# Identity turns on TensorE at the entry of each expert stage

### What is the reference?

```python
def grouped_moe(x, router_w, router_bias, w_up, w_down):
    probs = jax.nn.softmax((x @ router_w).astype(jnp.float32), axis=-1)
    ...
    combine = jnp.sum(jax.nn.one_hot(expert_idx, N_EXPERTS, dtype=jnp.float32) * gate[..., None], axis=-2)
    out = jnp.zeros_like(x)
    for e in range(N_EXPERTS):
        h_gate, h_up = jnp.split(x @ w_up[e], 2, axis=-1)
        out = out + combine[..., e:e + 1] * ((jax.nn.silu(h_gate) * h_up) @ w_down[e])
    return out
```

### What does the change do?

In `moe_pe`, behind the wait for `proj_free` and ahead of `turn_x(0)`, TensorE transposes the identity 84 times into bank 7, 128 columns at a time. Nothing reads the result, and the turns wait for no semaphore of their own. It is done once in each of the two expert stages.

```diff
+WARM_TURNS = 84
...
+                for k in range(WARM_TURNS):
+                    pe.transpose(ps[:, 7, k % 4 * P:(k % 4 + 1) * P], ident, ident)
                 turn_x(0)
                 up(0, 0)
                 turn_x(1)
```

### What does the profiler show before the change?

How to read it: one execution, slowest core, us unless ns; L and a number is a source line. 1 busy time by engine, 2 the same in 40 slices (tenths; PEclk the granted TensorE clock), 3 DMA queues, 4 the chain that set the end, 5 groups by cost and what they waited for, 6 DMA issues and landing times.

```text
span 1388.2 us, 16671 instructions
## 1 busy us (share of the span) xinstructions
PE 1138.8 (82%) x5782; PEld 884.3 (64%) x5782; DVE 935.5 (67%) x1088; ACT 695.7 (50%) x747; POOL 257.7 (19%) x261
## 2 busy tenths in 40 slices
PE   6979984599999998279999888788549999999920
PEld 4756674478888886156777555566537888888710
DVE  4366577498888887654333456648648888888844
ACT  4342223378777776322211566622327787877711
POOL 2021031251111122240000100002215111123223
PEclk9988985799999999589999999989569999999965
DMA  9222048269999997742342133324735999999731
GB/s 347 85 88 99 0 182 305 85 223 359 373 369 371 379 378 279 263 129 93 95 154 91 61 106 139 128 89 182 251 133 180 360 375 368 370 374 375 264 152 64
DMA packets 142512, 302.57 MB, mean 218 GB/s; under 512 B 11872, under 2 KB 12032, under 8 KB 142336
## 3 DMA queue, kind: packets, MB, share of 16 engines
q1 hardware_dynamic: 123008, 250.23, 50.4%
q0 software_dynamic: 19168, 51.31, 10.3%
q10 hardware_dynamic: 288, 0.40, 0.1%
HBM read 288.40 MB, written 30.28 MB: 230 GB/s over the span
## 4 chain that ended last, share of the span: by engine, by line
PE 43%; DVE 8%; ACT 2%; issue 2%; DMA 1%; POOL 0%; POOLq 0%; ACTq 0%; DVEq 0%; SPq 0%; PEldq 0%
PE ps L1469 11%; PE ps L1471 10%; PE ps L1470 10%; PE ps L1767 1%; PE ps L1748 1%; DVE x L1256 1%; PE ps L1786 1%; DVE wl L878 1%; PE ps L1673 1%; PE ps L1544 1%; PE ps L1492 1%; ACT kts L823 1%; ACT wh L619 1%; PE ps L1727 1%; DMA xg<-x_rows,gcur 1%
## 5 line engine op out<-in xcount | busy, mean ns | idle before, releaser
L878 DVE TENSOR_TENSOR wl<-raw,wh 128x2048 fp32r<-128x2048 f32 x210 | 481.0, 2314 | 209.6 <-ACT wh L619 206.3
L619 ACT ACTIVATE wh<-raw 128x2048 fp32r<-128x2048 f32 x210 | 398.3, 1914 | 182.4 <-PE ps L1471 123.9
L1469 PE MATMUL ps<-wh,xgTh 128*128 128x512 f32 x512 | 208.8, 408 | 6.7 <-DVE xgTl L1206 5.7
L1471 PE MATMUL ps<-wh,xgTl 128*128 128x512 f32 x512 | 204.1, 399 | 0.0
L1470 PE MATMUL ps<-wl,xgTh 128*128 128x512 f32 x512 | 203.1, 397 | 0.0
L1469 PE MATMUL ps<-wh,xTh 128*128 128x512 f32 x448 | 184.5, 412 | 12.1 <-DVE u L947 9.2
L1471 PE MATMUL ps<-wh,xTl 128*128 128x512 f32 x448 | 179.7, 401 | 0.0
L1470 PE MATMUL ps<-wl,xTh 128*128 128x512 f32 x448 | 179.3, 400 | 0.0
L1469 PEld LDWEIGHTS ps<-wh,xgTh 128*128 128x128 f32 x512 | 97.2, 190 | 35.9 <-DVE wl L878 8.2
L1469 PEld LDWEIGHTS ps<-wh,xTh 128*128 128x128 f32 x448 | 86.6, 193 | 46.0 <-issue 22.2
L1469 PE MATMUL ps<-wh,hTh 128*128 128x512 f32 x256 | 106.0, 414 | 10.0 <-DVE hTl L1217 10.0
(11 more groups left out here) (265 smaller groups left out, 1562.8 us busy)
## 6 DMA issues: line engine op xcount, KB each, us to landing
raw<-in_moe_w_up SPq DMA_DIRECT2D x120, 1024.0 KB, 10.6
raw<-in_moe_w_down SPq DMA_DIRECT2D x62, 1024.0 KB, 11.6
raw<-in_a_w_in SPq DMA_DIRECT2D x8, 1024.0 KB, 20.7
ahead_up<-in_moe_w_up SPq DMA_DIRECT2D x8, 1024.0 KB, 8.8
yl<-y_rows POOLq DMA_DIRECT2D x8, 1024.0 KB, 8.5
raw<-in_cache_k SPq DMA_DIRECT2D x16, 512.0 KB, 4.3
raw<-in_cache_v SPq DMA_DIRECT2D x16, 512.0 KB, 4.7
raw<-in_a_w_out SPq DMA_DIRECT2D x4, 1024.0 KB, 5.1
```

Of the source, the lines that this page charges most:

```text
L619: act.activation(wh[:, slot], src, ACT.Copy).then_inc(high[key], 1)
L878: dve.tensor_tensor(wl[:, slot], src, wh[:, slot].bitcast(F32), ALU.subtract).then_inc(low[key], 1)
L1469: pe.matmul(out, high_, w_high, start=start, stop=False)
L1471: return pe.matmul(out, low_, w_high, start=False, stop=stop)
```

### How fast was the old version?

| What | Value |
|---|---|
| Median of three runs | 1393.69 us (1389.16 to 1394.06) |
| The profiled execution's own time | 1389.97 us |
| Span of the profile | 1388.2 us |
| TensorE matmul busy | 1138.8 us (82%) |
| TensorE weight load busy | 884.3 us (64%) |
| VectorE busy | 935.5 us (67%) |
| ScalarE busy | 695.7 us (50%) |
| GpSimd busy | 257.7 us (19%) |
| Mean granted TensorE clock | 0.902 of full speed |

### What was expected?

TensorE was taken to bound the expert stages. Per layer, 0.9 us and 2.2 us saved, with turns ending 0.5 us after the gather, net 2.6 us; two layers 4 to 5 us, giving 1389.5 us, between 1384.5 and 1395.

### What happened to the run time?

Change in run time: -0.42%.

The change made the kernel faster: 1385.25 us median of 22 runs (1381.35 to 1390.21) beside 1391.53 us of 22 runs of the kernel before (1387.89 to 1396.23). The ratio is 0.9958, 95% interval 0.9945 to 0.9971: 5.8 us, between 4.0 and 7.7 us. A second set of runs, on another occasion, gave 0.9959 (0.9945 to 0.9974).

The account below looks back on a forecast made before the run.

Parts of the forecast that it names:

- TensorE stands idle before the first gathered turns: Layer 0's expert entry: 12.31 us idle; slow clock then costs 0.9 us in eight turns, about 2.2 us in twelve matmuls.
- The turns raise the clock on the way: Identity turns before the gather lands: clock rises after some 5 us, about 23 turns slow and 61 fast.
- The strongest way to the other side: Identity turns don't raise the clock, last until 260 us; each layer starts 6.7 us late: 1407 us; over 0.5% slower, 0.12.
- 84 turns take 11.6 us and end 0.5 us after the gather: Each expert entry: 4.9 us slow plus 6.7 us fast, ending at 253.8 us in layer 0; net gain 2.6 us a layer.
- The gain is kept: After the entries: TensorE is the bound, so most of the 2.6 us a layer is kept.
- A gain of 4 to 5 us: Whole kernel, both layers' entries together: 4 to 5 us, 0.3%, giving 1389.5 us; within 0.5% had chance 0.82.
- what the forecast let go back: After the entries: part of the gain may go back where a weight split comes just in time; no separate size given.

### Why was the prediction right, and where its sizes were off?

The main cause of the measured 5.8 us (between 4.0 and 7.7) is TensorE's clock at the entry of the two expert stages: with the 84 turns the first work there runs at the full clock (granted clock 1.00) and no longer at half of it (0.50). The measure is an entry: the stretch from the last matmuls of routing, which make the row lists, to the second set of eight turns of gathered rows (`turn_x(1)`), behind the first up projection. Without the identity turns, or with only 20 of them, it took 30.4 to 30.8 us in all six entries profiled. With the 84 turns it took 27.4 to 27.5 us in five entries out of six. That is 3.0 us an entry and 6.0 us for two. As many turns of 32x32, which kept the engine busy for 9 us and left the clock at 0.50, gained nothing (ratio 1.0004, 0.9991 to 1.0017).

- *TensorE stands idle before the first gathered turns, and starts them and the up projection at the slow clock: right.* The gap was 12.3 us. With the change the eight gathered turns took 1.09 us in place of 1.94 us, and the up projection's first matmuls started 0.23 us apart in place of 0.43 us. That shortened the two parts of layer 1's entry by 0.9 and 2.0 us; the forecast had 0.9 and 2.2 us a layer.
- *The turns raise the clock on the way: right.* The Trainium skill says in "TensorE: Matmul & The Clock Gate", Part 1: The HAM clock gate, that "the default state is throttled, and activity releases the throttle". The traces agree for full turns (0.50 at first, 1.00 by 248 us). The turns of 32x32, with the engine shown busy for 9.14 of 9.20 us, left it at 0.50.
- *The strongest way to the other side, turns that leave the clock low, so that each layer starts 6.7 us late and the kernel takes 1407 us: did not happen.* All eight entries profiled with 84 full turns, two of them in a kernel with 16 more turns behind the gathered ones, had the full clock when the gathered turns began.
- *84 turns take 11.6 us and end 0.5 us after the gather; net gain 2.6 us a layer: this was mis-sized.* In seven of the eight entries they took 10.9 us. With 0.21 us for a slow turn and 0.11 us for a fast one, and 0.27 us for the last one's tail, that is about 15 slow turns, where 23 were forecast. The gathered turns then began 12.7 to 12.8 us after the list products, as before (12.7 us), so nothing was delayed and the entry gained 3.0 us. In the eighth entry the turns took 12.2 us and the gathered ones began 0.9 us late. (The forecast's own sum, 242.1 + 11.6, gives 253.7 us for the end of the turns, not 253.8.)
- *The gain is kept, as TensorE is the bound afterwards: right.* From the second gathered turns of layer 1 to the last hidden rows the kernel took 282.4 us before and 282.3 us after, and from those of layer 0 to the attention layer 317.5 us in both.
- *The clock lasts through the wait in which ScalarE and VectorE split the gathered rows: assumed without saying so, and it fails at times.* In one entry of six, layer 0 of the change's first profile, the clock fell behind that wait of 2.37 us, and the entry gained 0.6 us in place of 3.0. With 16 further turns in the wait both entries held it, but so did both entries of the change without them in its second profile, so it is not shown that the wait is what loses the clock. The time with the 16 turns, ratio 0.9954 (0.9939 to 0.9969), can't be told from the change's 0.9958.
- *A gain of 4 to 5 us, 1389.5 us: within the range, near its lower end, as the gain was put too small.* The forecast took 4.2 us off the three-run median of 1393.69 us, and the measured median lies 4.25 us lower still. Of these, 2.2 us are the kernel before itself, whose median over 22 runs is 1391.53 us; 0.8 us is the 0.4 us more that each entry gained; and 1.0 us is what the forecast let go back (2.6 us twice is 5.2 us, of which it took off 4.2), while the two stretches above show 0.1 us at most. The rest, 0.3 us, is within the interval.

### What carries over to other kernels?

Where TensorE idles ahead of a long run of matmuls, read the distance between the starts of the first ones: here it was 0.43 us for a dozen matmuls and then 0.23 us, which prices the slow clock at once. Filler turns in a gap that exists anyway gave back 3.0 us an entry, and delayed the real work in one entry of eight only (by 0.9 us). Here they were full 128x128 turns that lasted until the data landed; 84 turns of 32x32 gained nothing, nor did 20 full turns that stopped 7 us early, and nothing between these was tried. A profile of one execution can hide such a gain (its span fell by 0.9 us here); compare stretches around the change, and times over many runs.

### What did the runs show of the hardware?

- A TensorE that the profile shows busy is not thereby at the full clock: 84 turns of 32x32 in 9.2 us left the granted clock at 0.50, 84 turns of 128x128 raised it after about 15 in most entries and about 27 in one (the entry of 12.2 us).
- The clock fell behind a wait of 2.37 us in one entry of six, with the same instructions ahead of it as in the others. In that entry it had risen later than in the rest; whether this is why was not tried.
- The granted clock differs from execution to execution in places that the change doesn't touch: for 850 to 900 us it was 0.93 in the profile before and 0.86 in the one after. Times of one and the same kernel spread over some 8 us (1387.89 to 1396.23), more than the change is worth. They go with the clock: of the 22 runs of the change, the seven with a mean granted clock of 0.908 or 0.909 took 1388.5 to 1390.2 us, and the eight with 0.912 to 0.915 took 1381.4 to 1383.8 us.
